# Two families of token sums of a Strassen-like projection, made on GpSimd instead of VectorE at the boundary of two layers

**Profiler page.** One profiled execution on the slowest core, in us unless ns is written; L12 is line 12 of the kernel. 1 busy time (PEld: TensorE's weight loads), 2 busy tenths in 40 slices (PEclk: granted clock), 3 DMA queues, 4 the chain that ended last, 5 costly groups with the idle time before them and its releaser, 6 DMA issues.

```text
span 2168.6 us, 31853 instructions
## 1 busy us (share of the span) xinstructions
PE 2107.2 (97%) x10880; PEld 1767.9 (82%) x10880; DVE 1628.4 (75%) x3673; ACT 1091.1 (50%) x2649; POOL 48.4 (2%) x65
## 2 busy tenths in 40 slices
PE   8999999999999995999999999999999999999996
PEld 8888888888888774888888888888888888888875
DVE  6777878787663568868888888888887888775485
ACT  5444444445553323455555555555555565564332
POOL 0000000000000021000000000000000000000031
PEclk9999999999999997999999999999999999999998
DMA  8311111111126542123233133133143233224643
GB/s 266 103 48 42 60 39 49 59 59 59 54 80 216 182 141 102 54 69 94 63 97 93 56 100 95 50 108 99 50 108 86 63 108 85 89 87 161 216 142 131
DMA packets 244619, 209.20 MB, mean 96 GB/s; under 512 B 21092, under 2 KB 198316, under 8 KB 244460
## 3 DMA queue, kind: packets, MB, share of 16 engines
q1 hardware_dynamic: 244460, 207.16, 31.8%
HBM read 172.60 MB, written 34.52 MB: 96 GB/s over the span
## 4 chain that ended last, share of the span: by engine, by line
PE 78%; DVE 13%; DMA 5%; issue 2%; ACT 2%; SPq 0%; DVEq 0%; ACTq 0%
PE bank L1086 15%; PE bank L1084 15%; PE bank L1085 15%; PE bank L1162 8%; PE bank L1134 7%; DVE work L1536 5%; PE bank L1256 4%; PE bank L1260 4%; PE bank L1262 4%; PE bank L1148 4%; DVE ring L1536 2%; DMA work<-weight_scratch 1%; DMA weight_scratch<-trig 1%; DVE x_ops L1536 1%; PE bank L1063 1%
## 5 line engine op out<-in xcount | busy, mean ns | idle before, releaser
L1084 PE MATMUL bank<-x_ops,ring 128*128 128x512 f32 (+1 forms) x1808 | 844.5, 467 | 16.9 <-issue 14.8
L1086 PE MATMUL bank<-x_ops,ring 128*128 128x512 f32 (+1 forms) x1808 | 698.9, 387 | 0.0
L1085 PE MATMUL bank<-x_ops,ring 128*128 128x512 f32 (+1 forms) x1808 | 697.0, 386 | 0.0
L1536 DVE SCALAR_TENSOR_TENSOR ring<-raw,ring 128x512 fp32r<-128x512 f32 x400 | 272.9, 684 | 232.9 <-ACT ring L1302 232.6
L1086 PEld LDWEIGHTS bank<-x_ops,ring 128*128 128x128 f32 x1808 | 341.0, 189 | 71.3
L1084 PEld LDWEIGHTS bank<-x_ops,ring 128*128 128x128 f32 x1808 | 345.7, 191 | 61.4 <-issue 15.5
L1363 ACT COPY work<-bank 128x256 f32<-128x256 f32 (+2 forms) x448 | 164.3, 367 | 430.1 <-PE bank L1148 429.3
L1085 PEld LDWEIGHTS bank<-x_ops,ring 128*128 128x128 f32 x1808 | 345.5, 191 | 37.5
L1302 ACT CAST ring<-raw 128x512 fp32r<-128x512 f32 x400 | 246.5, 618 | 198.4 <-PE bank L1262 173.0
L1162 PEld LDWEIGHTS bank<-work 128*128 128x128 f32 x1744 | 262.2, 190 | 44.4 <-ACT work L1363 3.9
L1380 ACT ACTIVATE work<-work,soft 128x256 f32<-128x256 f32 (+2 forms) x448 | 226.5, 506 | 134.3 <-DVE soft L1680 132.6
(11 more groups left out here) (74 smaller groups left out, 2020.8 us busy)
## 6 DMA issues: line engine op xcount, KB each, us to landing
raw<-in_w_in_b SPq DMA_DIRECT2D x160, 256.0 KB, 3.1
raw<-in_w_out SPq DMA_DIRECT2D x128, 256.0 KB, 2.9
raw<-in_w_in_a SPq DMA_DIRECT2D x80, 256.0 KB, 3.0
work<-weight_scratch SPq DMA_DIRECT2D x24, 768.0 KB, 5.2
y_scratch<-work SPq DMA_DIRECT2D x32, 512.0 KB, 2.8
x_ops<-y_scratch SPq DMA_DIRECT2D x64, 256.0 KB, 3.7
work<-v_scratch SPq DMA_DIRECT2D x48, 256.0 KB, 4.4
raw<-in_w_mkv SPq DMA_DIRECT2D x32, 256.0 KB, 5.1
```

The lines of the kernel that those rows point to most:

```text
L1084: nc.tensor.matmul(dst, w_h, x_h, start=start, stop=False, skip_group_check=again)
L1085: nc.tensor.matmul(dst, w_h, x_l, start=False, stop=False, skip_group_check=again)
L1086: return nc.tensor.matmul(dst, w_l, x_h, start=False, stop=stop, skip_group_check=again)
L1536: return nc.vector.scalar_tensor_tensor(out=dst, in0=a, scalar=1.0, in1=b, op0=ALU.mult, op1=op)
```

**Starting point.**

| what | value |
|---|---|
| median of 3 runs | 2171.51 us (2170.78 to 2174.21) |
| the profiled execution: time, span | 2170.46 us, 2168.6 us |
| TensorE matmul busy | 2107.2 us (97%) |
| VectorE busy | 1628.4 us (75%) |
| ScalarE busy | 1091.1 us (50%) |
| GpSimd busy | 48.4 us (2%), 65 instructions |
| the chain that ended last, by engine | TensorE 78%, VectorE 13%, DMA 5% |

**Reference program.**

```python
def reference(x, mem, w_in_a, sink_a, w_in_b, w_in_c, rpb_c, w_mkv, w_out, ln_g, ln_b):
    for i in range(DEPTH):                      # DEPTH = 2: kind 0, then kind 1
        if kind == 0:
            q, k, v, mq, gate = split_proj(jnp.einsum('bld,de->ble', x, w_in_a[j]), SPLIT_A)
            o_mix = mixer_a(...)
        elif kind == 1:
            q, k, v, mq, gate = split_proj(jnp.einsum('bld,de->ble', x, w_in_b[j]), SPLIT_B)
            o_mix = mixer_b(...)
        o_mem = memory_attention(to_heads(mq, MEM_HEADS), mem, w_mkv[i])
        y = jnp.concatenate([o_mix, o_mem], axis=1).transpose(0, 2, 1, 3).reshape(b, L, D_INNER)
        y = y * jax.nn.silu(gate)
        branch = jnp.einsum('ble,ed->bld', y, w_out[i])
        x = layer_norm(ALPHA * x + branch, ln_g[i], ln_b[i])
    return x
```

**Change tried.** The four T3 sums and the four sums B21 - T2 of the second layer are taken out of VectorE's stream and put into GpSimd's, behind its part of the first layer's normalisation. On GpSimd each T3 block waits until VectorE has finished T2 of the same block, and each block of B21 - T2 waits until TensorE has transposed the T1 block that it overwrites. The data, the buffers and the semaphores that the readers wait for stay as they were, and so does the first layer.

```diff
@@ GpSimd
+            def last_token_sums():
+
+                for i in range(4):
+                    wait_rows(pool, 1, i)
+                    wait_rows(pool, 1, 4 + i)
+                    pool.wait_ge(t2_done, 4 + i + 1)
+                    nc.gpsimd.tensor_tensor(t3_rows[:, i, :], rows[:, 4 + i, HALF:D],
+                                            rows[:, 4 + i, 0:HALF], ALU.subtract).then_inc(t3_done, 1)
+                for i in range(4):
+                    pool.wait_ge(xt_ready, x_number(1, 1, i) + 1)
+                    nc.gpsimd.tensor_tensor(t1_rows[:, i, :], rows[:, i, HALF:D], t2_rows[:, i, :],
+                                            ALU.subtract).then_inc(t4_done, 1)
+
             pool.wait_ge(const_in, 16 * 5)
             run(0)
             norms(0)
+            last_token_sums()
             run(1)
             norms(1)
@@ VectorE, run(layer)
                     if T < STEPS and T % 4 == 0:
-                        if layer == 1 and T in (4, 8):
-                            for i in range(4):
-                                (third_token_sums, fourth_token_sums)[T // 4 - 1](1, i)
                         for op in X_BEFORE[layer][T // 4]:
                             for i in range(4):
                                 x_group(layer, op, i)
```

**Forecast.** TensorE was taken to bound the kernel, but VectorE where the change acts; four turns adding 4.5 to 5.6 us, less 2.4 us removed, gave about 2.6 us later: 2174.0 us, 8 in 10 between 2169.5 and 2177.5.

**Outcome.** The edit hardly moved the run time (+0.16%).

| | before | after |
|---|---|---|
| median of 21 runs | 2170.98 us (2168.43 to 2175.78) | 2174.10 us (2172.55 to 2179.32) |
| span of the profiled execution | 2168.6 us | 2172.2 us |
| GpSimd busy, instructions | 48.4 us, 65 | 59.6 us, 73 |

The ratio of after to before is 1.0016, with a 95% interval of 1.0010 to 1.0022: 0.16% slower, which is 2.2 to 4.8 us. (The two medians alone differ by 3.12 us, 0.14%.)

A forecast was written before the change was run, and what follows sets the result against it.

The forecast's parts named there:

- T3 lies on the path: Second layer, VectorE just ahead of the x_ops write that ends TensorE's 2.77 us idling: the four T3 sums, 2.49 us, delay TensorE.
- B21 - T2 does not lie on it: VectorE's four later sums in the second layer: VectorE idled 0.71 us after them for ScalarE, so removing them shortens nothing.
- The engines take turns where both of VectorE's operands lie in SBUF, and not where one lies in PSUM: GpSimd beside VectorE's T1 and T2 sums: each turn costs VectorE 1.13 to 1.39 us; beside operations with a PSUM operand, nothing.
- The sum: VectorE's stream before the x_ops write: four turns add 4.5 to 5.6 us, 2.4 us leave; 2.1 to 3.2 us later, say 2.6.
- The way to clearly slower: The four later GpSimd operations also stop VectorE's splits from PSUM: 4 x 1.3 = 5.2 us more, 2179 us; slower 0.22.
- Behind this point TensorE is busy, and the delay stays to the end: After the second layer's x_ops write and transposes: TensorE has no idle time to absorb the delay, say 2.6 us, which stays.

**Why the prediction was right.**

In what follows T3 and B21 - T2 are the two families of four sums that moved, T1 and T2 the eight sums that VectorE kept, and low parts the operands that VectorE makes by a subtraction from a PSUM bank, with the high part in SBUF, and that TensorE's products wait for.

**The main cause.** The change costs 0.16% (medians 2174.10 against 2170.98 us) because GpSimd's four T3 subtractions run just where VectorE makes T1 and T2, whose operands both lie in SBUF, and the two engines take turns there. VectorE's eight sums grew from 5.40 to 8.27 us and the sum behind them from 0.68 to 1.74, 3.93 us in all, for T3's own 2.4 us that left its stream. Held back until VectorE worked on operands from PSUM, the same GpSimd instructions left T1 and T2 at 5.40 us, and the kernel took 2168.84 us, 0.03 to 0.22% below the kernel before.

**T3 lies on the path: right.** The prediction read it from T3's 2.49 us just ahead of the write that TensorE waited for. When T3 left VectorE without a collision, TensorE's wait of 2.77 us fell to 0.39, which is those 2.4 us.

**B21 - T2 does not lie on it: right.** VectorE's wait for ScalarE behind these sums was 0.71 us before and 3.15 after: the 2.4 us removed became idle time. With these sums put back on VectorE and T3 alone on GpSimd, the kernel took 2172.81 us, and the stretch from the layer's first low parts (j = 0) to TensorE's fifth product took 34.39 us, against 34.31 with the whole change and 31.99 before.

**The engines take turns where both of VectorE's operands lie in SBUF, and not where one lies in PSUM: right.** The prediction took it from one pair of rows of the kernel before: a subtraction beside a GpSimd addition of 2.78 us was recorded at 2.89 us. The second half, which it had from small operations only, holds for large ones: the low parts took 0.61 to 0.65 us each beside GpSimd. The Trainium skill, SBUF — State Buffer, section "Who interferes with whom", states both halves: an instruction of VectorE with two SBUF inputs contends with a GpSimd instruction that reads SBUF, and one with at most one SBUF input outside the two-port modes does not. The traces here agree: 8.27 us against 5.40 for eight sums, and 0.61 us each for low parts.

**The sum: right in total, with two terms off.** The prediction put four turns of 1.13 to 1.39 us into VectorE's stream, 4.5 to 5.6 us in all, and so a delay of 2.1 to 3.2 us. A turn cost VectorE 0.98 us (3.93 / 4), less than the 1.55 us that GpSimd's operation is recorded with: that span seems to hold GpSimd's own wait for VectorE too, since the first T3 is recorded from 850.01 us, 0.44 us before the VectorE sum then under way ended. This makes 1.54 us on VectorE. The second term was missing: TensorE's granted clock fell from 2.4 to 1.2 GHz during its longer wait, 3.99 in place of 2.77 us, and not 1.7 us into the next transposes, so these took 3.65 us in place of 2.88. With T3 alone on GpSimd the wait was 3.98 us and the transposes again took 3.65. Together the stretch grew by 2.32 us; 2.6 had been forecast. That the two errors nearly cancel is luck: with the turn at its measured cost the prediction's own sum gives 1.5 us. So is the closeness of the forecast 2174.0 to the measured 2174.10, for it was counted from a median of three runs, 2171.51, and the one beside the change was 2170.98.

**The way to clearly slower did not come.** It would have needed the four later GpSimd operations to stop the low parts from PSUM, 5.2 us more; the low parts beside them took 0.65 us each.

**Behind this point TensorE is busy, and the delay stays to the end: TensorE is busy, the rest stays open.** From 890 us to the end TensorE was busy for 1253.3 of 1278 us before. But the delay cannot be followed to the end in one execution: from the fifth product to the end of the span the profiled ones took 1290.2 us before, 1291.9 after, 1293.3 with T3 alone on GpSimd, 1288.5 with B21 - T2 alone and 1291.6 with GpSimd held back, in no order with the changes. Only the medians over many runs follow the stretch, in direction and not in size: where it was 2.3, 2.4 and 4.7 us longer the kernel took 3.1, 2.7 and 6.4 us more, and where it was 3.7 us shorter 1.25 us less.

**What stays open.** The stretch accounts for 2.32 us, and the medians differ by 3.1, with an interval of 2.2 to 4.8. The remainder has no place that the traces show.

**What to carry to other kernels.**

Before work goes to GpSimd, look at what VectorE does in the same microseconds: where its operands both lie in SBUF the two take turns, and here each 128x512 GpSimd subtraction cost VectorE 0.98 to 1.07 us, more than the 0.6 us that making the same sum itself took. Beside VectorE instructions that read a PSUM bank the same work was free, and one wait that moved it there turned a loss of 0.16% into a gain of 0.12% (interval 0.03 to 0.22%). So an offload needs a place in time as well as an engine, and a GpSimd start as early as the data allow was the worse one, even for sums off the path.

**What the runs showed of the hardware beyond the prediction.**

- The turns alternate. With B21 - T2 alone on GpSimd, four GpSimd subtractions, each ready before its turn, and four VectorE sums, side by side, took 6.47 and 6.77 us: neither engine got all its work done first. Beside VectorE's reads of PSUM, GpSimd needed 5.03 us for four.
- TensorE's granted clock makes the cost of a gap uneven. With 0.39 us of idling ahead of the transposes it stayed at 2.4 GHz; with 2.77 us it fell to 1.2 GHz 1.7 us after work had begun again, and rose at 863.7; with 3.99 us it was at 1.2 GHz from 858.9, 0.9 us before the transposes, until 865.7. The length of the gap does not by itself say when the clock falls: here it fell 3.1 us into the idling, but with B21 - T2 alone on GpSimd, where TensorE idled 6.60 us, only 5.0 us into it, at 860.9. So how much of the transposes' 0.77 us another execution would show is open.
- From the start of the second product to that of the third it was 4.51 us with GpSimd held back, at the full clock (860.52 to 865.03), and 5.71 before and 5.74 after. The 3.71 us by which the held-back GpSimd shortened the stretch are 2.17 by which the transposes began sooner, 0.35 in the transposes and 1.2 here, the last two given back by the clock.
